# Separate rings of eight slots for the gathered U rows and V rows of a PEER layer

### What does this kernel compute?

```python
SEQ, D_MODEL, PEER_HEADS, PEER_TOPK, PEER_TOK_BLOCK = 512, 1024, 8, 16, 128
s1, i1 = lax.top_k(sc[:, :, 0], PEER_TOPK)
s2, i2 = lax.top_k(sc[:, :, 1], PEER_TOPK)
cand = (s1[..., :, None] + s2[..., None, :]).reshape(T, PEER_HEADS, PEER_TOPK * PEER_TOPK)
cidx = (i1[..., :, None] * PEER_NKEYS + i2[..., None, :]).reshape(T, PEER_HEADS, PEER_TOPK * PEER_TOPK)
top_s, pos = lax.top_k(cand, PEER_TOPK)
eidx = jnp.take_along_axis(cidx, pos, axis=-1)
gates = jax.nn.softmax(top_s, axis=-1).astype(h.dtype)

def block(args):                       # 4 blocks of 128 tokens
    xb, eb, gb = args
    a = jax.nn.gelu(jnp.einsum('td,thkd->thk', xb, u[eb]), approximate=False)
    return jnp.einsum('thk,thkd->td', gb * a, vtab[eb])
```

### What does the change do?

The ring is split: slots 0 to 7 hold U rows, slots 8 to 15 V rows, and row k of a head uses slot k mod 8 of its half. GpSimd issues U row k of a head and V row k of the head before alternately; it keeps the numbers of four heads in turn for that. The V rows of the last head come alone at the end. VectorE closes a block after the dots, weights and route of the next block's first head. The first two heads use the same ring for U. The diff (the parts that only follow the new slots in TensorE's and VectorE's shared last rows are cut):

```diff
--- before.py
+++ after.py
@@ -35,7 +35,7 @@
     BARRED = -1.0e35
     NW = 2
     RING = 16
-    EARLY = 8
+    HALF = RING // 2
     ROUTE_STEPS = 32
     SHARED = 4
     AHEAD = 2
@@ -288,7 +288,6 @@
         step_seen = sem("step_seen")
         idx_set = sem("idx_set")
         row_in = [sem(f"row_in{s}") for s in range(RING)]
-        early_in = [sem(f"early_in{s}") for s in range(EARLY)]
         u_used = sem("u_used")
         v_used = sem("v_used")
         diag_ready = sem("diag_ready")
@@ -444,8 +443,11 @@
             pool.memset(zeros, 0.0).then_inc(const, 1)
 
 
+            now_of = [idx_now[:, 0:PK], idx_now[:, PK:2 * PK],
+                      gqk[:, 0:PK].bitcast(u32), gqk[:, PK:2 * PK].bitcast(u32)]
+
             def take_numbers(head, parity):
-                now = idx_now[:, parity * PK:(parity + 1) * PK]
+                now = now_of[parity]
                 pool.wait_ge(route_step, head * ROUTE_STEPS + ROUTE_STEPS)
                 pool.sem_inc(slot_free, 1)
 
@@ -454,42 +456,52 @@
                 pool.wait_ge(idx_set, head + 1)
                 return now
 
-            def gather(src, k, now, slot, arrived):
+            def gather_u(now, k):
                 pool.sem_inc(slot_free, 1)
                 pool.indirect_dma_start(
-                    rows[:, slot, :], None, src[0],
-                    bass.IndirectOffsetOnAxis(ap=now[:, k:k + 1], axis=0)).then_inc(arrived[slot], 16)
+                    rows[:, k % HALF, :], None, peer_u[0],
+                    bass.IndirectOffsetOnAxis(ap=now[:, k:k + 1], axis=0)).then_inc(row_in[k % HALF], 16)
+
+            def gather_v(now, k):
+                pool.sem_inc(slot_free, 1)
+                pool.indirect_dma_start(
+                    rows[:, HALF + k % HALF, :], None, peer_v[0],
+                    bass.IndirectOffsetOnAxis(ap=now[:, k:k + 1], axis=0)).then_inc(row_in[HALF + k % HALF], 16)
 
             def gather_head(head, parity):
+
                 now = take_numbers(head, parity)
-
-                for src, used, n in ((peer_u, v_used, 1 - PK), (peer_v, u_used, 1)):
-                    for k in range(PK):
-
-                        pool.wait_ge(used, PK * head + k + n)
-                        gather(src, k, now, k, row_in)
-
-
-            numbers = [take_numbers(0, 0)]
+                last = now_of[(parity - 1) % 4]
+                for k in range(PK):
+                    pool.wait_ge(u_used, PK * head + k + (1 - HALF))
+                    gather_u(now, k)
+                    pool.wait_ge(v_used, PK * head + k + (1 - HALF - PK))
+                    gather_v(last, k)
+
+
+            first = take_numbers(0, 0)
             pool.wait_ge(filled, fills[("qry", 7)] + 1)
-            for n in range(2 * PK):
-                if n == PK:
-                    numbers.append(take_numbers(1, 1))
-                if n >= EARLY:
-                    pool.wait_ge(u_used, n - EARLY + 1)
-                gather(peer_u, n % PK, numbers[n // PK], n % EARLY, early_in)
-
-            for n in range(2 * PK):
-                if n < EARLY:
-                    pool.wait_ge(u_used, 2 * PK - EARLY + n + 1)
-                elif n == EARLY:
-                    pool.wait_ge(filled, fills[("qry", 15)] + 1)
-                elif n >= PK:
-                    pool.wait_ge(v_used, n - PK + 1)
-                gather(peer_v, n % PK, numbers[n // PK], n % PK, row_in)
-            with pool.Fori(1, NB * PH // 2) as i:
-                for u in range(2):
-                    gather_head(2 * i + u, u)
+            for k in range(PK):
+                if k >= HALF:
+                    pool.wait_ge(u_used, k - HALF + 1)
+                gather_u(first, k)
+            second = take_numbers(1, 1)
+            for k in range(PK):
+                pool.wait_ge(u_used, PK + k - HALF + 1)
+                gather_u(second, k)
+            pool.wait_ge(filled, fills[("qry", 15)] + 1)
+            for k in range(PK):
+                if k >= HALF:
+                    pool.wait_ge(v_used, k - HALF + 1)
+                gather_v(first, k)
+            for head in range(2, 4):
+                gather_head(head, head)
+            with pool.Fori(1, NB * PH // 4) as i:
+                for u in range(4):
+                    gather_head(4 * i + u, u)
+            for k in range(PK):
+                pool.wait_ge(v_used, PK * (NB * PH - 1) + k - HALF + 1)
+                gather_v(now_of[3], k)
 
         @block.scalar
         def _(act):
@@ -706,7 +718,7 @@
                                      ps[:, 0:2, :], ACT.Copy)
                 nc.scalar.activation(AI[:, 0:4096].rearrange("p (b j n) -> p b j n", b=2, j=16)[:, :, j, :],
                                      ps[:, 2:4, :], ACT.Copy).then_inc(act_read, 1)
-            def weigh(i, more, products=aw[:, 0:PK]):
+            def weigh(i, more, products=aw[:, 0:PK], again=True):
 
                 act.wait_ge(u_used, i * PK + PK)
                 nc.scalar.activation(aw[:, PK:2 * PK], products, ACT.Gelu).then_inc(gelu_ready, 1)
@@ -714,14 +726,14 @@
                 for k in range(PK):
 
 
-                    if products is next_products:
-                        act.wait_ge(v_used, k + 1)
+                    if again:
+                        act.wait_ge(v_used, i * PK + (k + 1 - PK))
                     nc.scalar.activation(diag[:, k, :], ident[:, :], ACT.Copy,
                                          scale=aw[:, 2 * PK + k:2 * PK + k + 1]).then_inc(diag_ready, 1)
                 if more:
                     gates_exp(i + (1 + AHEAD))
 
-            weigh(0, True)
+            weigh(0, True, again=False)
             weigh(1, True, next_products)
             with act.Fori(2, NB * PH - AHEAD) as i:
                 weigh(i, True)
@@ -933,10 +945,11 @@
             def add_head(i, arrived, ks=PK, ends=False):
 
                 for k in range(ks):
-                    pe.wait_ge(row_in[k], arrived)
+                    slot = HALF + k % HALF
+                    pe.wait_ge(row_in[slot], arrived + 16 * (k // HALF))
                     pe.wait_ge(diag_ready, i * PK + (k + 1))
                     for h in range(2):
-                        last = nc.tensor.matmul(sums[:, h, :], diag[:, k, :], rows[:, k, 512 * h:512 * h + 512],
+                        last = nc.tensor.matmul(sums[:, h, :], diag[:, k, :], rows[:, slot, 512 * h:512 * h + 512],
                                                 start=False, stop=ends and k == ks - 1)
                     last.then_inc(v_used, 1)
 
@@ -950,12 +963,12 @@
                 if b == 0:
                     add_head(0, 16)
                 with pe.Fori(max(1, PH * b), min(PH * (b + 1), NB * PH - 1)) as i:
-                    add_head(i, i * 32)
+                    add_head(i, i * 32 + 16)
                 if b + 1 < NB:
                     for h in range(2):
                         last = nc.tensor.matmul(sums[:, h, :], zeros[:, 0:P], zeros[:, :], start=False, stop=True)
                     last.then_inc(summed, 1)
-            add_head(NB * PH - 1, (NB * PH - 1) * 32, PK - SHARED, ends=True)
+            add_head(NB * PH - 1, (NB * PH - 1) * 32 + 16, PK - SHARED, ends=True)
 
         @block.vector
         def _(dve):
@@ -1287,11 +1300,11 @@
                                              scalar=float(NKEYS), in1=number[:, 1, :], op0=ALU.mult, op1=ALU.add))
                 assert at[1] == ROUTE_STEPS, at[1]
 
-            def dots(b, i, arrived, slots=PK, signals=row_in, products=aw[:, 0:PK], first=False):
+            def dots(b, i, arrived, products=aw[:, 0:PK], first=False):
 
                 for k in range(PK):
-                    slot = k % slots
-                    dve.wait_ge(signals[slot], arrived + 16 * (k // slots))
+                    slot = k % HALF
+                    dve.wait_ge(row_in[slot], arrived + 16 * (k // HALF))
                     if k >= 2 or not first:
 
                         dve.wait_ge(u_used, i * PK + (k - 1))
@@ -1307,55 +1320,66 @@
             for n in range(AHEAD):
                 fill_read(dve, ("sc", 2 * n + 1))
                 route(0, n)
-            for b in range(NB):
-
-                turn = PH * (b + 1) - AHEAD
-                if b == 0:
-                    dots(0, 0, 16, EARLY, early_in, first=True)
-                    dots(0, 1, 16 + 16 * PK // EARLY, EARLY, early_in, next_products)
-                    fill_read(dve, ("sc", 15))
-                    for i in range(2):
-                        weights(i)
-                        route(0, i + AHEAD)
-                with dve.Fori(max(2, PH * b), turn) as i:
-                    dots(b, i, i * 32 - 16)
-                    weights(i)
-                    route(b, i + AHEAD)
-                with dve.Fori(turn, PH * (b + 1)) as i:
-                    dots(b, i, i * 32 - 16)
-                    weights(i)
-                    if b + 1 < NB:
-                        route(b + 1, i + AHEAD)
-                if b == NB - 1:
-
-                    head = NB * PH - 1
```

(68 more changed lines are left out.)

### What does the profiler show before the change?

How to read it: one execution, slowest core, us unless ns; L and a number is a source line. 1 busy time by engine, 2 the same in 40 slices (tenths; PEclk the granted TensorE clock), 3 DMA queues, 4 the chain that set the end, 5 groups by cost and what they waited for, 6 DMA issues and landing times.

```text
span 2132.2 us, 19546 instructions
## 1 busy us (share of the span) xinstructions
PE 1650.8 (77%) x4256; PEld 774.1 (36%) x4256; DVE 1280.8 (60%) x2916; ACT 424.5 (20%) x990; POOL 1093.8 (51%) x1077
## 2 busy tenths in 40 slices
PE   5999899999999995777656776567775676856676
PEld 2544654544455542333222332223332232322232
DVE  5124568561325666767586767657677676777645
ACT  2122332222021221211112111112111211112110
POOL 0000000000002767777677777777777777777775
PEclk9999989789999998888877888788888787987888
DMA  9124422103222999999999999999999999999998
GB/s 348 50 79 158 158 80 92 66 0 119 109 79 83 332 345 364 386 388 388 402 321 369 395 388 383 380 361 340 391 389 383 378 407 339 385 380 382 346 395 317
DMA packets 172896, 610.56 MB, mean 286 GB/s; under 512 B 22449, under 2 KB 22577, under 8 KB 172849
## 3 DMA queue, kind: packets, MB, share of 16 engines
q0 software_dynamic: 147456, 536.94, 66.4%
q1 hardware_dynamic: 25394, 73.08, 9.1%
HBM read 607.85 MB, written 2.10 MB: 286 GB/s over the span
## 4 chain that ended last, share of the span: by engine, by line
PE 63%; issue 12%; DMA 9%; DVE 8%; POOL 4%; ACT 2%; SPq 0%; POOLq 0%; DVEq 0%; ACTq 0%
PE PS L939 35%; PE PS L747 22%; DMA WR<-in_peer_u,idx_now 8%; POOL WR L459 4%; DVE MODS L1298 3%; PE PS L903 3%; PE PS L753 1%; DVE VG L1157 1%; DVE selw L1156 1%; DMA XR<-in_x 1%; PE PS L927 1%; ACT SM L719 1%; DVE VG L1148 0%; DVE aw L1298 0%; PE PS L771 0%
## 5 line engine op out<-in xcount | busy, mean ns | idle before, releaser
L939 PE MATMUL PS<-WR,SM 128*128 128x512 f32 x2032 | 946.1, 629 | 419.5 <-ACT SM L719 410.8
L1298 DVE CUSTOM_DVE_ANT_0 MODS<-WR,HT 128x1024 f32<-128x1024 f32 x512 | 621.9, 1225 | 237.0 <-DMA WR<-in_peer_u,idx_now 223.7
L939 PEld LDWEIGHTS PS<-WR,SM 128*128 128x128 f32 x2032 | 408.9, 203 | 957.5 <-issue 512.4
L459 POOL DMA_INDIRECT WR<-in_peer_u,idx_now x512 | 543.2, 1061 | 195.3 <-issue 125.6
L459 POOL DMA_INDIRECT WR<-in_peer_v,idx_now x512 | 532.9, 1041 | 172.4 <-issue 144.7
L747 PE MATMUL PS<-HT,WR 128*128 128x512 f32 x464 | 207.3, 607 | 0.0
L712 ACT ACTIVATE aw<-aw 128x16 f32<-128x16 f32 x32 | 6.9, 216 | 991.6 <-DVE aw L1298 991.6
L719 ACT ACTIVATE SM<-ident,aw 128x128 f32<-128x128 f32 x512 | 153.6, 387 | 23.4 <-DVE aw L1304 15.7
L747 PEld LDWEIGHTS PS<-HT,WR 128*128 128x128 f32 x464 | 89.9, 196 | 111.6 <-issue 111.4
L422 POOL MEMSET SM<- 128x512 f32 x1 | 0.5, 524 | 227.9 <-PE PS L753 227.9
L747 PE MATMUL PS<-FQ,WR 128*128 128x512 f32 x256 | 112.6, 593 | 0.0
(11 more groups left out here) (207 smaller groups left out, 1241.9 us busy)
## 6 DMA issues: line engine op xcount, KB each, us to landing
WR<-in_w_in SPq DMA_DIRECT2D x4, 4096.0 KB, 12.9
WR<-in_w_ada SPq DMA_DIRECT2D x4, 4096.0 KB, 13.3
WR<-in_w_ada SPq DMA_DIRECT2D x4, 2048.0 KB, 13.4
WR<-in_peer_wq SPq DMA_DIRECT2D x2, 4096.0 KB, 15.0
WR<-in_peer_u,idx_now POOLq DMA_INDIRECT x512, 5.9
WR<-in_peer_v,idx_now POOLq DMA_INDIRECT x512, 6.4
WR<-in_w_out SPq DMA_DIRECT2D x1, 4096.0 KB, 12.8
WR<-in_w_in SPq DMA_DIRECT2D x1, 3072.0 KB, 13.2
```

Of the source, the lines that this page charges most:

```text
L459: pool.indirect_dma_start(rows[:, slot, :], None, src[0], bass.IndirectOffsetOnAxis(ap=now[:, k:k + 1], axis=0)).then_inc(arrived[slot], 16)
L939: last = nc.tensor.matmul(sums[:, h, :], diag[:, k, :], rows[:, k, 512 * h:512 * h + 512], start=False, stop=ends and k == ks - 1)
L1298: V.tensor_tensor_reduce(unread[:, k % 2, :], rows[:, slot, :], h2[:, b, :], 1.0, 0.0, ALU.mult, ALU.add, products[:, k:k + 1]).then_inc(u ...
```

### How long did it take before?

| | before |
|---|---|
| time, median of 3 (lowest to highest) | 2124.56 us (2115.69 to 2128.52) |
| span of the profiled execution | 2132.2 us |
| GpSimd busy | 1093.8 us (51%) |
| TensorE busy, mean granted clock 1100 to 1400 us | 1650.8 us (77%), 0.84 |
| VectorE busy | 1280.8 us (60%) |
| gathers of U, of V | 512, 512 |
| median from issue to landing, U, V | 5.9 us, 6.4 us |
| DMA engines' share and rate, 1100 to 1400 us | 1.00, 381 GB/s |
| VectorE idle before the dots | 237.0 us, of it 223.7 us for a U row to land |
| TensorE idle before the sums | 419.5 us, of it 410.8 us for a diagonal of ScalarE |

### What happened to the run time?

The edit cost 7.1% of the run time.

The kernel after took 2273.68 us (median of 4, 2268.71 to 2283.18) beside 2122.47 us of before: a ratio of 1.0713, 95% interval 1.0675 to 1.0752. It is 151 us slower, far outside the predicted range of 2085 to 2200 us.

The account below looks back on a forecast made before the run. The prediction took GpSimd's issue of the gathers as the bound. Heads +33 us, closing blocks +9, last head +5, block ends -30 gave +17 us, rounded up to 25: 2150 us, range 2085 to 2200.

Parts of the forecast that it names:

- GpSimd's issue of 1024 gathers: Bound of the kernel before: a head takes 44.4 us, and 32 undisturbed gathers need about 39.5 us of it.
- the price of a head: Steady state: 45.5 us a head after the change against 44.4 before, +33 us over 30 heads.
- Stretching: Gathers beside backlog dots: eight dots stretch four gathers by 1.05 us each, 4.2 us at most, 3 taken a head.
- The loop: Each head: route with weights 16.8, dot 1.2, seven pairs of gathers 17.4, landing 5.9, last dot 1.2: 42.5 us.
- The ends of blocks: Three block ends: removing wait and backlog gains perhaps 10 us each, 30 in all; closing blocks on VectorE adds 9 us.
- The 5 us that the prediction gave the last head: Last head: its V rows now wait for eight slots, adding perhaps 5 us.
- TensorE doesn't bound: TensorE, idle for 13 us a head before, gets its rows spread out and does not bound.
- The prediction's case for a faster kernel: Half-density dots: nearly all gathers at 1.24 us, heads 42.5 us, kernel about 2050 us; faster by over 1% given 0.25.

### Why was the prediction wrong: eight U slots and alternate rows cost each head 5.9 us, not 1.1?

The kernel after is 151 us slower because GpSimd's gathers are held longer by VectorE's dot products (77 us more inside the gathers) and GpSimd waits longer ahead of them, mostly for a free U slot (72 us more). The prediction took GpSimd's issue of 1024 gathers as what bounds the kernel. That was right for the kernel before: shortening VectorE's route (the search for the experts) by some 8 us a head changed it by only 6 us. The whole loss does show on GpSimd: its busy and idle time ahead of gathers grew by 149.5 us, the span by 148.9 us. But in the kernel after VectorE's route is part of the chain, and shortening it took 105 us off.

**The failing step is the price of a head.** The prediction had 44.4 us before and 45.5 us after, +33 us over 30 heads. Measured over 22 heads away from the ends of blocks it is 43.69 and 49.55 us, +129 us for these alone. One term was missing and one was too small.

- *Stretching.* A gather that GpSimd begins while VectorE runs a dot product of 1.22 us is held until the dot's end, and itself ends 0.81 us after it: 1.99 us instead of 0.94 us at worst. The time by which gathers are so lengthened is called stretching here. The prediction took 3 us a head in the loop for this, counting only the dots from the backlog (dots on rows that already lie there, back to back), and took for granted that single dots do no harm. It measured 6.31 us a head against 3.08 us before, 194 us against 117 us in all. Dots from a backlog took 97 us of it, 3.0 us a head over 32 heads, as taken. Dots that stand alone took 87 us, a term that the sum lacked. In the kernel before most dots came at the pace of the gathers, and a gather begun in one lost 0.17 us, as 215 of these 330 began in the dot's last 0.2 us; with U every second gather the dots stand some 2.5 us apart, and a gather begun in one lost 0.40 us. That the dots are the cause is shown by leaving out half of each: with the same rows gathered the stretching was 36 us in the kernel after and 19 us in the kernel before, and the times 2130.34 and 2040.96 us, one run each.
- *The loop.* The prediction said that the route fills the eight U slots, so that the ninth row waits for the first dot, and that this closes a loop of route, dot, seven pairs of gathers, landing and dot. The trace shows it link by link, but longer than 45.5 us. One such loop took 48.2 us: 16.5 us from the last dot to the route's end, 0.75 us to the first dot, 1.15 us of dot, 0.9 us to the ninth row's issue, 21.1 us to the sixteenth's, 6.7 us to its dot and 1.15 us of dot. Over 20 such loops the mean is 49.2 us, 3.7 us over the sum: the seven pairs took 5.1 us more than undisturbed ones, where 3 were taken, the landing 6.2 us instead of 5.9, and the rest, with the signals between engines, about 1.3 us more than the sum allowed. GpSimd's waiting grew from 0.73 to 3.09 us a head. With the route shortened it was 0.67 us, and the kernel after took 2168.84 us.

The two shares can be laid side by side. With the route shortened, where hardly any waits are left, after is 55 us slower than before (2168.84 and 2114.15 us): that is stretching, 170 against 104 us. With half of each dot left out, where little stretching is left, after is 89 us slower (2130.34 and 2040.96 us): that is mostly waiting, 138 against 64 us over all gathers. They add up to 144 of the 151 us. How much of the loss is due to the split of the ring and how much to the alternation stays open, as no run separates them cleanly.

**More U slots alone don't repair it.** With sixteen U slots and four V slots a head away from the ends of blocks waited only 0.87 us, but stretching rose to 7.14 us, and the head still took 48.48 us. What the ring no longer held back came as a longer backlog: gathers begun in its dots lost 113 us instead of 97. So taking away the limit of eight slots is worth only 1.07 us a head as long as dots hold gathers; with the rows at this rate, the stretching takes up what the waiting leaves.

**The ends of blocks brought a gain, as forecast, of about 14 us or somewhat more.** The prediction gave 30 us for the waits and backlog at the three ends, less 9 us for closing a block later, 21 us net. Measured against each kernel's own other heads, the first two heads behind each end cost 27.7 us extra before and 5.6 us after, which would be 22 us. But the kernel after closes a block a head later, and with the third head counted too it is 28.9 against 14.7 us, a gain of 14 us. The loss of the other heads hid it. TensorE does wait 14.4 us at each end now (43.1 us at three) for VectorE to read the sums, and eight V slots mostly cover it: GpSimd's longest idle time before a V row there is 2.4 to 3.3 us. The 5 us that the prediction gave the last head were not measured by themselves: the start and the end of the PEER part together cost 7 us more.

**TensorE doesn't bound,** as said: its idle time before the sums is 429.3 us, against 419.5 us.

**The prediction's case for a faster kernel** was that dots at half the density would let nearly all gathers run at 1.24 us. It failed on the same point: density isn't what counts, but whether a gather begins inside a dot. In the kernel before, 330 gathers began in dots that kept their pace, at 0.17 us each; the change left 21 such, and 218 in dots that stand alone, at 0.40 us.

By the Trainium skill, "GPSIMD Engine Reference", section Key points, GpSimd shares its interfaces to SBUF (the memory on the chip that holds the rows) with VectorE, with contention when VectorE's instruction has two SBUF inputs, which a dot has. The traces agree: a gather takes up to 1.99 us instead of 0.94 us beside dots of 1.22 us, and at most 1.48 us beside dots of 0.69 us.

### To carry to other kernels

Where one engine issues gathers and another computes on what lands, look at what a gather lasts when it begins inside a compute instruction, not only at busy shares. A stream in which the two keep the same pace may be cheap by its phase (when in the dot each gather begins); splitting a ring or mixing two streams changes that phase for every row. And before a ring is cut in half, compare the time that it lasts at the new rate with the longest pause of its consumer, here 8 x 2.5 = 20 us against a route, weights and first dot of 18.4 us plus the rows already on their way.

### What did the hardware show that was not expected?

A gather begun in a dot ends 0.81 us after the dot's end, whenever it began, and two engines with periods of 1.15 and 1.24 us can lock in the bad phase: GpSimd issues one gather for each two dots, 2.29 us apart, for as long as dots run back to back. The estimate from these numbers agrees: the next gather begins 0.81 + 0.30 us after the end of a dot of 1.22 us, 2.33 us after its start, and with dots 1.15 us apart that is 0.03 us into the next but one, which holds it for nearly its whole length. With dots 1.24 us apart it is 0.13 us before the end of the next one, and nothing is lost. Of 1024 gathers 25 lasted over 1.9 us before, 96 after, and none with half of each dot left out.

TensorE's granted clock rose although the kernel is slower. Table by window of after, 1100 to 1400 us: length, busy time and instructions of each engine, then the granted clock, the DMA share and GB/s.

```profile
1100.00:1400.00 300.00, 199.83 (x392) 70.27 (x392) 183.52 (x454) 46.66 (x120) 219.68 (x199) 0.95 0.93 337
```

It is 0.95 here, near the upper level of 2.4 GHz, against 0.84 before. Before, TensorE stood idle for about 13 us in each head, and the granted clock was 0.50 from 1333 to 1341 us, inside such a pause, and 0.88 in the 13 us after it, as the same table of before shows:

```profile
1333.00:1341.00 8.00, 0.00 (x0) 0.00 (x0) 6.57 (x12) 0.41 (x2) 6.47 (x6) 0.50 0.98 361
1341.00:1354.00 13.00, 12.74 (x27) 5.70 (x28) 8.98 (x36) 7.37 (x19) 9.65 (x11) 0.88 0.99 384
```

After, the pauses within one head are 0.5 to 2.7 us long. Nothing was gained by it, since rows arrive every 2.5 us or later and four matmuls take 1.98 us.
